# A two-layer diffusion trunk: transposed expert outputs, column groups of TensorE, folded Fourier sums and an earlier choice of tokens

### What is the reference?

```
h   = rms_norm(x, norm1_w) * (1 + sc1) + sh1          # modulation from cond @ w_ada
qkv, z, gates, sb, sc, su, fu = split(h @ w_in)
dn  = bidirectional gated DeltaNet(qkv, z, gates)      # 4 heads x 128
y   = concat(dn, sb * conv3(sc * su), fourier_mix(fu)) @ w_out
x   = x + g1 * y
h   = rms_norm(x, norm2_w) * (1 + sc2) + sh2
aff = softmax(h @ w_router)                            # 16 experts
top_w, top_i = top_k(aff.T, cap)                       # each expert picks: 128 latent, 32 context tokens
hid = silu(xe @ w_gate) * (xe @ w_up)                  # xe = h[top_i], 1024 wide
x   = x + g2 * scatter_add((hid @ w_down) * top_w)

def fourier_mix(u):   # 4 groups of 64 channels; latent and context apart
    return real(fft2(u, axes=(positions, channels), norm='ortho'))
```

### What was edited?

1. **Experts.** Down projection with the hidden as stationary operand and 512 weight columns moving: tokens come out as rows. The 32 context tokens give four column quarters of 256, each onto its own 32 output partitions. No turning back; g2 is a row vector `g1b`, made once before the experts. Context tokens are gathered and scattered as 128 quarter rows. `ring_free` comes from ScalarE (0 to 3) and VectorE (4, 5 together).
2. **Levels.** U and D laid out direction first; one predicated copy per group; D merged from PSUM from the second level on; U before D on the first level.
3. **Gates and router.** The weights (padded to 32 columns) are stationary, tokens move; contraction block k goes to output partitions 32 (k mod 4); ScalarE copies, and a matmul with `quarter_sum` adds the four groups.
4. **Fourier.** Positions n and 1024 - n are added (cosine) and subtracted (sine) before the transforms, which then run over 512 positions plus the middle one.
5. **Projection and choice.** Router and turn one tile earlier; latent affinities are turned inside the last projection tile, and VectorE's rounds interleave with the work for the two context tiles. Context tiles are normed and modulated by ScalarE alone.
6. `hw_free` is signalled by ScalarE.

```diff
@@ heads, levels
-                        for h in range(2):
-                            last = v.copy_predicated(part(U[:, a:b, h], s, h), part(over(partner[i], b - a), s, h),
-                                                     part(chunks(PROD[g])[:, 0:b - a], s, h))
-                        last.then_inc(u_merged, 1)
+                        v.copy_predicated(both_ways(U, a, b, s), over(partner[i], b - a),
+                                          blocks(chunks(PROD[g])[:, 0:b - a], s)).then_inc(u_merged, 1)
...
                         if i:
                             dve.wait_ge(back_sb, 3 * (i - 1) + g + 1)
+                            src = chunks(BACK[g])[:, 0:b - a]
...
+                        v.copy_predicated(both_ways(DD, a, b, s), over(partner[i], b - a), blocks(src, s)
+                                          ).then_inc(d_merged, 1)
@@ heads, TensorE
-                    pe.wait_ge(kv_ps, 2)
-                    pe.sem_inc(hw_free[0], 1)
@@ norm and gates, TensorE (GATE_TILES = 4, 8, 10)
-                        for k in range(KT):
-                            mm(ps[:, 7 * BANK + 16 * u:7 * BANK + 16 * u + 16], hT[:, k, P * u:P * u + P], w16[:, k, :],
-                               start=(k == 0), stop=(k == KT - 1))
+                        if t in GATE_TILES:
...
+                            for k in range(KT):
+                                j = k % 4
+                                last = mm(GATE_ROWS[g][32 * j:32 * j + 32, 0:b - a], w16[:, k, :], hT[:, k, a:b],
+                                          start=(k < 4), stop=(k >= 4))
...
+                for u in range(T):
+                    mm(ps[:, 7 * BANK + 16 * u:7 * BANK + 16 * u + 16], gate_rows[:, P * u:P * u + P], quarter_sum,
+                       start=True, stop=True)
@@ Fourier, VectorE and TensorE (HT = 4)
+                    v.tensor_tensor(folded(t, 0)[:, 1:half], u[:, 1:half], u[:, LAT - 1:half:-1], ALU.add)
+                    v.tensor_tensor(folded(t, 1)[:, 1:half], u[:, 1:half], u[:, LAT - 1:half:-1], ALU.subtract
+                                    ).then_inc(halves_folded, 1)
...
+                        for cc in range(HT):
+                            for i in range(2):
+                                last = mm(dst[:, 256 * cc + P * i:256 * cc + P * i + P], folded(t, i)[:, P * cc:P * cc + P],
+                                          chdft[:, P * i:P * i + P], start=True, stop=True)
...
-                        for m in range(LT):
+                        for m in range(HT):
                             last = mm(ps[:, bank * BANK:(bank + 1) * BANK], Y[:, m, P * i:P * i + P], table(i)[:, m, :],
...
+                        if i == 0:
+                            last = mm(ps[:, bank * BANK:(bank + 1) * BANK], Y[0:1, HT, 0:P], last_cosine,
+                                      start=False, stop=True)
@@ projection, TensorE (new order of one tile)
+                    mix_part(i, 0, range(2))
+                    if i >= 2:
+                        router_sum(i - 2)
+                    mix_part(i, 0, range(2, 5))
+                    if i == LT + 1:
+                        pe.wait_ge(mix_gated, LT + 1)
+                        pe.wait_ge(aff_ready, LT)
+                        for j in range(4):
+                            last = transposes(ps[0:48, P * j:P * j + P], affs[:, j, 0:48])
+                        last.then_inc(aff_rows_ps, 1)
+                    mix_part(i, 0, range(5, KT))
+                    mix_part(i, 1, range(4))
+                    if i >= 1:
+                        turn_x2(i - 1)
+                    mix_part(i, 1, range(4, KT)).then_inc(mix_ps, 1)
+                    if i >= 1:
+                        router(i - 1)
@@ choice, VectorE
+                for r in range(4):
+                    top_eight(r, 48)
+                gate_mix(T - 1)
+                top_eight(4, 48)
+                logit_max(T - 2)
+                top_eight(5, 48)
+                affinities(T - 2)
+                inverse_ms(T - 1)
+                for r in range(6, 10):
+                    top_eight(r, 48)
+                logit_max(T - 1)
+                top_eight(10, 48)
+                affinities(T - 1)
+                top_eight(11, 48)
+                dve.wait_ge(aff_rows_ps, 2)
...
+                for r in range(12, 16):
+                    top_eight(r, LISTS)
@@ experts, TensorE
-                            if m % 4 == 3:
-                                pe.wait_ge(E["gu_ps"], m + 1)
-                                pe.sem_inc(ring_free[2 * half], 1)
...
+                        for half in range(2):
+                            arrived(4 + half)
+                            at = (6 + half) * BANK
                             for k in range(KT):
-                                last = mm(ps[:, at:at + CAP], slot(4 + half)[:, k, P * (m % 4):P * (m % 4) + P],
-                                          hid[:, k, :], start=(k == 0), stop=(k == KT - 1))
...
+                                last = mm(ps[:, at:at + BANK], hid[:, k, 0:CAPL], slot(4 + half)[:, k, :],
+                                          start=(k == 0), stop=(k == KT - 1))
+                        last.then_inc(E["ye_ps"], 1)
+                        for k in range(KT):
+                            for j in range(QUARTERS):
+                                at = QW * (j % 2)
+                                last = mm(ps[CAPC * j:CAPC * j + CAPC, 3 * BANK:3 * BANK + QW], hid[:, k, CAPL:CAP],
+                                          slot(4 + j // 2)[:, k, at:at + QW], start=(k == 0), stop=(k == KT - 1))
+                        last.then_inc(E["ye_ps"], 1)
@@ experts, VectorE
-                        v.tensor_scalar(yeL[b], ps[:, 0:D], cur[:, b, 0:1], None, ALU.mult).then_inc(E["ye_sb"], 1)
+                        v.scalar_tensor_tensor(out=yeL[b], in0=ps[:, 6 * BANK:8 * BANK], scalar=cur[:, b, 0:1],
+                                               in1=g1b[:, 0, :], op0=ALU.mult, op1=ALU.mult).then_inc(E["ye_sb"], 1)
+                        dve.wait_ge(E["ye_ps"], 2)
+                        for half in range(2):
+                            dve.sem_inc(ring_free[4 + half], 1)
@@ experts, GpSimd
-                    for s, (dst, n) in enumerate(((xeL[b], CAPL), (xeC[b], CAPC))):
-                        g.indirect_dma_start(out=dst, out_offset=None, in_=xnorm,
-                                             in_offset=bass.IndirectOffsetOnAxis(ap=curi[0:n, b, s:s + 1], axis=0)
+                    for s, (dst, rows_of) in enumerate(((xeL[b], xnorm), (xeC[b], xnorm_q))):
+                        g.indirect_dma_start(out=dst, out_offset=None, in_=rows_of,
+                                             in_offset=bass.IndirectOffsetOnAxis(ap=curi[:, b, s:s + 1], axis=0)
```

More of the change, by code:

```diff
@@ new lines, in mix_part, with turn_x2 @@
+                def mix_part(i, half, ks):
+                    at = (2 * (i % 2) + half) * BANK
+                    for k in ks:
+                        w = wo_end if (half, k) == (1, KT - 1) else wo[half][:, k, :]
+                        last = mm(ps[:, at:at + 512], yT3[:, k, P * i:P * i + P], w, start=(k == 0), stop=(k == KT - 1))
+                    return last
+                def turn_x2(u):
+                    pe.wait_ge(x2_normed, u + 1)
+                    if u >= 1:
+                        pe.wait_ge(h2_dve, h2_by_dve(u - 1))
+                        pe.wait_ge(h2_act, h2_by_act(u - 1))
+                    for k in range(KT):
+                        last = transposes(ps[:, 4 * BANK + P * k:4 * BANK + P * k + P], xn[u % 2][:, P * k:P * k + P])
+                    last.then_inc(x2T_ps, 1)
@@ new lines, in router @@
+                def router(u):
+                    pe.wait_ge(h2_dve, h2_by_dve(u))
+                    pe.wait_ge(h2_act, h2_by_act(u))
+                    if u >= 1:
+                        pe.wait_ge(logit_rows_sb, u)
+                    for k in range(KT):
+                        j = k % 4
+                        last = mm(ps[32 * j:32 * j + 32, 6 * BANK:6 * BANK + P], wr[:, k, :], h2T[u % 2][:, k, :],
+                                  start=(k < 4), stop=(k >= 4))
+                    last.then_inc(logit_rows_ps, 1)
@@ L859, in _ @@
+                router_sum(T - 2)
+                turn_x2(T - 1)
+                router(T - 1)
+                router_sum(T - 1)
                 pe.wait_ge(aff_ready, T)
-                for j in range(4):
-                    last = transposes(ps[0:LISTS, 7 * BANK + P * j:7 * BANK + P * j + P], affs[:, j])
+                for j in range(CT):
+                    last = transposes(ps[0:LISTS, BANK + P * j:BANK + P * j + P], affs[:, j])
                 last.then_inc(aff_rows_ps, 1)
+                pe.wait_ge(diag2_ready, 2)
@@ L864, in _ @@
+                for k in range(KT):
+                    mm(ps[:, 2 * BANK + P * k:2 * BANK + P * k + P], ones, diag2[0][:, k], start=True, stop=True)
+                for j in range(QUARTERS):
```

(16 more changed lines are left out.)

409 lines of the change are left out of this document (211 added, 198 removed).

### What does the profiler show before the change?

The page is one execution under the profiler, slowest core; times in us unless marked ns, Lnnn a source line. Parts: engine busy times, 40 slices in busy tenths (PEclk is TensorE's granted clock), DMA queues, the critical chain, the costliest instruction groups (busy, mean ns, idle before and its releaser), DMA issues. The chain is left out here.

```text
span 4421.5 us, 56797 instructions
## 1 busy us (share of the span) xinstructions
PE 3990.9 (90%) x22911; PEld 3222.2 (73%) x22911; DVE 1300.1 (29%) x2754; ACT 1032.3 (23%) x2405; POOL 1316.2 (30%) x1080
## 2 busy tenths in 40 slices
PE   7998988989959999999978988988995899999996
PEld 4576675645549999999966675665543899999995
DVE  3366375401241011111026375472025011111012
ACT  2333333201301111111133333331122111111112
POOL 0548357200112222222208357460010222122221
PEclk7999999999979999999969999999997999999998
DMA  6011011014337777777431011111142577777774
GB/s 243 25 46 47 22 39 34 25 49 165 109 135 238 238 260 241 243 255 251 146 85 46 24 39 34 40 44 38 62 152 105 186 258 237 247 257 244 249 239 163
DMA packets 402728, 614.91 MB, mean 139 GB/s; under 512 B 15110, under 2 KB 167916, under 8 KB 402636
## 3 DMA queue, kind: packets, MB, share of 16 engines
q1 hardware_dynamic: 389980, 570.63, 37.8%
q0 software_dynamic: 12672, 43.26, 4.2%
HBM read 561.42 MB, written 53.48 MB: 139 GB/s over the span
## 5 line engine op out<-in xcount | busy, mean ns | idle before, releaser
L905 PE MATMUL ps<-area,ring 128*128 128x160 f32 x8192 | 1133.3, 300 | 27.4 <-DMA ring<-in_w_up_dram 27.4
L905 PEld LDWEIGHTS ps<-area,ring 128*128 128x128 f32 x8192 | 1118.9, 191 | 40.2 <-issue 39.1
L573 PE MATMUL ps<-ring 128*128 128x512 f32 (+1 forms) x1920 | 709.6, 530 | 31.9 <-DMA ring<-in_w_in_dram 22.5
L573 PEld LDWEIGHTS ps<-ring 128*128 128x128 f32 x1920 | 367.9, 193 | 365.6 <-issue 350.9
L938 PE MATMUL ps<-area,ring 128*128 128x160 f32 x4096 | 597.2, 300 | 0.0
L938 PEld LDWEIGHTS ps<-area,ring 128*128 128x128 f32 x4096 | 562.8, 190 | 4.2
L536 PE MATMUL ps<-cst,area 128*128 128x128 f32 (+3 forms) x2188 | 330.4, 286 | 193.1 <-DVE area L1444 77.1
L1609 POOL DMA_INDIRECT xres<-area,curi x64 | 95.6, 1493 | 1174.3 <-DVE area L1486 1164.6
L536 PEld LDWEIGHTS ps<-cst,area 128*128 128x128 f32 (+3 forms) x2188 | 255.8, 148 | 242.6 <-issue 81.8
L1480 DVE TENSOR_TENSOR area<-ps,area 128x160 f32<-128x160 f32 x256 | 83.1, 325 | 1051.1 <-ACT area L1136 1051.1
L1136 ACT ACTIVATE area<-ps 128x160 f32<-128x160 f32 x256 | 77.8, 304 | 1027.6 <-PE ps L905 1027.6
(11 more groups left out here) (237 smaller groups left out, 4435.9 us busy)
## 6 DMA issues: line engine op xcount, KB each, us to landing
ring<-in_w_gate_dram SPq DMA_DIRECT2D x64, 2048.0 KB, 7.8
ring<-in_w_up_dram SPq DMA_DIRECT2D x64, 2048.0 KB, 12.7
ring<-in_w_down_dram SPq DMA_DIRECT2D x64, 2048.0 KB, 8.7
ring<-in_w_ada_dram SPq DMA_DIRECT2D x64, 512.0 KB, 3.8
area<-xres SPq DMA_DIRECT2D x50, 512.0 KB, 4.2
ring<-in_w_in_dram SPq DMA_DIRECT2D x48, 512.0 KB, 6.1
area<-in_w_ada_dram SPq DMA_DIRECT2D x32, 512.0 KB, 13.7
xres<-area SPq DMA_DIRECT2D x28, 512.0 KB, 2.6
```

Of the source, the lines that this page charges most:

```text
L573: last = mm(dst[:, a:b], hw[:, j, k, :], hT[:, k, a:b], start=(k == 0), stop=(k == KT - 1))
L905: last = mm(ps[:, at:at + CAP], slot(2 * half + i)[:, k, P * (m % 4):P * (m % 4) + P], xeT[b][:, k, :], start=(k == 0), stop=(k == KT - 1))
```

### How fast was the old version?

| | us |
|---|---|
| median of 3 runs | 4424.92 (4420.19 to 4425.79) |
| profiled execution | 4423.44 |
| its span | 4421.5 |
| TensorE matmuls busy | 3990.9 (90%) |
| TensorE weight loads busy (overlapping) | 3222.2 (73%) |
| VectorE / ScalarE / GpSimd busy | 1300.1 / 1032.3 / 1316.2 |
| mean DMA rate | 139 GB/s |

### What was predicted before the run?

TensorE was taken to bound most stages, VectorE the choice of tokens. Experts 32, choice 46, Fourier 33, heads 44, gates 12 and signals 1 summed to 168 us off 4423.4: 4255 us, 8-in-10 range 4130 to 4400.

### What happened to the run time?

New time over old: 0.9319, so faster.

The changed kernel took 4120.73 us (median of four, 4117.23 to 4128.43) against 4422.56 for the one before (median of four): ratio 0.9319 [0.9303, 0.9336], 6.8% faster. The profiled execution took 4128.4 us (span 4126.5), 295.0 less than the 4423.4 of before.

A forecast was written before the change was run, and what follows sets the result against it.

The forecast's parts named there:

- The step that failed: Experts' down projection: context matmuls half overlapped, 6.9 us; period 57.7 instead of 58.7 us, 32 us gained over 32 experts.
- The bounds, 13.8 and 3.5: Experts' context part in us: quarters one after the other, or wholly side by side; 189 us lost or 141 won.
- Rival 2: Experts: column groups overlap wholly, expert 54.3 us, 141 us won, kernel 4146 us; chance 0.23.
- Gates: Gates stage: fewer TensorE instructions in seven tiles, less the row-wise groups' cost; net 6 us a layer, 12 us (0 to 20).
- rival 3: Experts stay at 58.7 us since drains or later-arriving down weights eat the gain; kernel 4287 us; chance 0.15.
- drains: Experts: a tiling mode change might drain TensorE; two an expert would add to the period; none seen, none priced.
- Projection and choice: Choice of tokens: rounds start inside the last projection tile, 21.7 us a layer, plus router 1.3; 46 us (36 to 52).
- Fourier: Fourier stage: folding shortens channel transforms by 3.3 us and each position transform by 6.6; 16.5 a layer, 33 us (26 to 38).
- Heads: Heads' levels: cheaper VectorE copies remove TensorE's waits, 5.5 us a head, 44 us (20 to 60).
- 0.5 taken: Heads' first level: D still reads SBUF and comes after U; 0.5 us won to 1.5 lost, 0.5 taken.
- if a one-instruction copy cost more than its halves, this goes first: Heads: the condition under which the 44 us gain (5.5 us a head) would be lost first.
- Signals: Experts: gate and up 35.1 us instead of 36.5 without TensorE's two stops; signals moved to ScalarE in the branches, 1 us.

The follow-up runs named there:

- e1: Changed kernel with the context matmuls ordered one quarter after another, eight matmuls (sixteen instructions) in a row per quarter: 4377.07 us, ratio 0.9895.
- e2: Changed kernel with the context matmuls taking two k blocks (four instructions) of one quarter, then of the next: 4128.19 us, ratio 0.9333.
- e11: Changed kernel with the context matmuls taking four k blocks (eight instructions) of one quarter, then of the next: 4277.11 us, ratio 0.9671.
- e8: Changed kernel with VectorE's first twelve rounds of the choice moved behind the last tile's affinities: 4170.39 us, ratio 0.9431.
- e7: Changed kernel with the Fourier fold undone (tables over 1024 positions, ten channel tiles): 4156.47 us, ratio 0.9392.
- e6: Changed kernel with TensorE instead of ScalarE signalling the gate and up weight slots free, waiting for its own last result: 4168.83 us, ratio 0.9424.
- e13: e12 with the first level's D copies in halves as well: 4067.3 us, ratio 0.9187.
- e4: Changed kernel with GpSimd waiting for the first level's third D copy before its two value products: 4102.8 us, ratio 0.9276.
- e3: Changed kernel with D of group 0 ahead of U at the first level, as before the change: 4109.02 us, ratio 0.9289.
- e9: Changed kernel with the edits of e3 and e4 together: 4113.85 us, ratio 0.9308.
- e10: e9 with each first-level U copy as two instructions, one for each direction: 4092.04 us, ratio 0.9243.
- e12: e4 with U copies in halves at the first two levels and D copies in halves at the second: 4080.04 us, ratio 0.9229.

### Why was the prediction wrong?

**The step that failed** is in the experts: "I take half, 6.9: instructions are issued in order, the two halves of one matmul use the same quarter of the array, so only the second half of one quarter and the first half of the next can run together." The bounds, 13.8 and 3.5, were right, and so was everything around it: 50.8 forecast, 54.02 - 3.59 = 50.43 measured. The part itself took 3.59. The pairwise dependence is real but doesn't stop the issue: e1, e2 and e11 show one instruction running on a quarter and three waiting for it, while others start. That is (6.9 - 3.6) x 32 = 106 us. The 0.37 that an expert took less elsewhere are 12 more, and the ends of the expert stages took about 2 back: 116.

Rival 2 named this outcome (expert 54.3, measured 54.02) and gave 4146. The range's low end, 4130, left only 16 us below it for everything else. Gates and choice together came out 29 us better than forecast and the heads 15 worse, and the median lies 8 us under the profiled execution; so the result fell out of the range as well.

By the 3.07 times that the Trainium skill gives for four row tiles (TensorE: Matmul & The Clock Gate, Measured speedup vs the span model) the part would have been 4.5 us, an estimate; the measurement is better still, 3.9 times.

The new fetch order of the down weights, rival 3's mechanism, costs nothing that these rows show: TensorE is busy for all of 866.44 us. Nor did drains hold the experts at 58.7; the two changes of tile are 0.09 us each.

**Gates: 12.9 and 14.1 us in the two layers instead of 6.** In part the same error at another place. The two wide row groups, priced at 3.4 to 6.9 us each, took:

```profile
82.52 2.81 PE L623 MATMUL ps<-ring,w 128*32 128x512 f32 x16
...
95.34 3.22 PE L623 MATMUL ps<-ring,w 128*32 128x512 f32 x16
```

The clock was at 1.2 GHz for most of both. The first of them delays nothing later on: the turns start at 80.62 and, two tiles on, at 86.72, ScalarE's step of 3.05 us twice. The forecast charged every group 2.5 us.

**Projection and choice: 29.8 a layer instead of 23.** The router's 16 instructions (1.86 before) take

```profile
1022.35 0.65 PE L887 MATMUL ps<-area,wr 128*32 128x128 f32 x16
1022.92 1.99 PE L868 MATMUL ps<-area,ring 128*128 128x512 f32 x4
```

0.57 us from start to start, not 0.9: 4.8 us a layer are won up to the last tile's start (143.13 to 138.34) where 1.3 was taken, and the lists come 48.7 instead of 51.5 us after it. The mechanism is the predicted one (e8); how the 4.8 us divide between the router and the new order of its pieces was not measured.

**Fourier: 15.05 a layer instead of 16.5.** Mechanism right (e7), each part a little smaller. The channel part is 964.97 - 958.64 = 6.33 us against 9.26 in e7, 2.9 won instead of 3.3; one position transform 11.14 us from start to start against 17.25, 6.1 won instead of 6.6. (Position transforms start at 970.08 and 981.22 in the changed kernel, at 974.09 and 991.34 in e7.)

**Heads: 3.6 a head instead of 5.5.** From the third level on VectorE needs 1.70 + 1.8 us a level, the 3.6 forecast. In the first head everything from the second level's first product to the scan takes 35.6 us instead of 42.2: 6.6 won, where 4.5 were forecast. The first level failed: from the turn of LM to the second level's first product it takes 19.0 us instead of 15.3 (191.41 to 210.45; before, 206.54 to 221.79). That is 3.8 lost, where "0.5 taken" stood between 0.5 won and 1.5 lost. The clause "if a one-instruction copy cost more than its halves, this goes first" is what happened, at short runs only. TensorE's stops in this level are 1.93, 1.50, 1.97 and 1.15 us:

```profile
194.60 1.89 PE L714 MATMUL ps<-area,LM 128*128 128x128 f32 x12 [1.93 <-DVE area L1351]
197.98 1.23 PE L714 MATMUL ps<-area,LM 128*128 128x128 f32 x8 [1.50 <-DVE area L1351]
201.18 2.99 PE L720 MATMUL ps<-area 128*128 128x128 f32 x12 [1.97 <-DVE area L1361]
205.31 2.05 PE L720 MATMUL ps<-area 128*128 128x128 f32 x8 [1.15 <-DVE area L1361]
```

Over all eight heads the levels won 33.6 us (465.5 to 431.9), 4.2 a head; the stage won only 28.8, since the stretches between the levels got longer (last section).

**Signals: right in the experts.** e6 gives back 1.5 us an expert where 1.4 was reckoned. In the branches the forecast 1 us did not come (-0.6).

### What carries over to other kernels?

Where a matmul has few output rows, spread its blocks over the four 32-partition output groups and change the group at every block: that gave nearly four times here, and runs of four instructions in one group lose next to nothing, while longer ones overlap by only about four instructions a seam. When two copies are joined into one instruction, look at the length of the runs in its pattern first; at one element the joined form cost almost twice its halves. And where one unmeasured rate multiplies 32 times, the forecast is a choice between its bounds: an argument about issue order that no row shows is no reason to trust a value between them; and a range has to leave room on both sides of the outer one for the errors of all other terms. Last, compare small edits by the stretch that they touch as well as by the kernel's time: here the clock outside that stretch moved the time by as much as the edits did.

### What was not expected of the hardware?

TensorE's clock moved the heads' time, inside the levels and outside. After the first two stops of the first level the granted clock was at its lower level (1.2 GHz) in the changed kernel, and at its upper one (2.4 GHz) in the levels of all eight heads of e13. The windows are of the changed kernel and of e13:

```profile
192.15:201.18 9.03, 3.63 (x25) 2.88 (x24) 9.03 (x5) 2.12 (x5) 8.95 (x5) 0.96 0.00 1
201.18:210.45 9.27, 8.02 (x35) 7.34 (x35) 7.04 (x6) 2.17 (x4) 8.62 (x8) 0.50 0.00 0
```

```profile
188.00:198.00 10.00, 9.12 (x57) 6.89 (x55) 7.53 (x15) 2.89 (x6) 4.25 (x2) 1.00 0.16 48
198.00:208.00 10.00, 9.06 (x76) 8.55 (x76) 7.53 (x16) 5.05 (x11) 9.51 (x7) 1.00 0.01 2
```

TensorE was busy for 3.63 of 9.03 us before the fall. The fourteen transposes behind the stops (from 207.16) took 3.19 us, 1.69 at the same place in e13. So a shorter VectorE copy paid twice, once as a stop and once as clock.

Outside the levels the price can be read without any edit. From the first scan step of a head to the next head's turn of LM, TensorE runs the same program in the changed kernel and in all experiments. Three such stretches of one execution of e4:

```profile
243.67:364.65 120.98, 116.77 (x488) 74.83 (x489) 48.58 (x115) 40.18 (x85) 59.81 (x44) 0.99 0.11 30
589.71:708.98 119.27, 115.09 (x488) 73.30 (x489) 48.58 (x115) 40.17 (x85) 61.38 (x45) 1.00 0.13 34
2592.92:2715.51 122.59, 118.42 (x488) 75.93 (x489) 48.58 (x115) 40.18 (x85) 61.34 (x45) 0.97 0.12 33
```

They held 3.4, 0 and 6.8 us at 1.2 GHz. In the 78 such stretches of the thirteen kernels with the change, each is 119.3, 121.0 or 122.6 us long (within 0.1), with 0, 3.4 or 6.8 us of the lower clock in it: half a microsecond is lost for each at 1.2 GHz. What makes the clock fall there isn't shown; it differs between heads of one execution. Of the profiled executions, with the mean over heads:

| kernel | levels, us a head | at 1.2 GHz in all levels, us | stretch between, us |
|---|---|---|---|
| before | 58.2 | 48 | 120.9 |
| changed | 54.0 | 75 | 121.5 |
| e3 | 52.3 | 54 | 120.4 |
| e4 | 51.6 | 20 | 120.4 |
| e9 | 51.4 | 51 | 122.1 |
| e10 | 49.2 | 31 | 121.3 |
| e12 | 48.6 | 0 | 120.4 |
| e13 | 45.9 | 0 | 121.0 |

In the levels each edit won something, and e9's 51.4 is below e3's and e4's. Its stretches between are 1.7 us a head longer than e4's, 10.2 us in the six that lie between heads; the two profiled executions differ by 6.6. So a few microseconds between two of these kernels can come from the clock alone.
